# Opening of an adaLN attention block as one pipeline: modulation sums on DVE, two x tiles loaded earlier

### What does this kernel compute?

```python
def reference(x, c, w_in, w_out, rel_bias, lam_q1, ..., w_ada, b_ada, ln_g, ln_b):   # x 1x2048x1024, float32
    ada = jax.nn.silu(c) @ w_ada[layer] + b_ada[layer]
    shift, scale, gate = jnp.split(ada, 3, axis=-1)
    h = _layernorm(x) * (1.0 + scale[:, None]) + shift[:, None]
    proj = h @ w_in[layer]                       # q, k, v, gate of two head groups, and 8 forget columns
    ...
    ya = _diff_attention(aq, ak, av, rel_bias, lam, lam_init, diff_norm_g[layer])
    yb = _forgetting_attention(bq, bk, bv, log_f)
    y = jnp.concatenate([ya * jax.nn.silu(ag), yb * jax.nn.silu(bg)], axis=-1) @ w_out[layer]
    x = _layernorm_affine(DEEPNORM_ALPHA * x + gate[:, None] * y, ln_g[layer], ln_b[layer])
```

### Which lines change?

- The shift sums of the second half move from TensorE to DVE: shift and scale of that half are now summed in one DVE instruction 1024 wide. TensorE then turns both sums into columns with 8 small matmuls.
- Two tiles of chunk 1 of x are loaded ahead of the second half of `w_ada`, the other two behind it. DVE takes four of their eight half-tile statistics inside the loop over steps 0 to 3.
- The high part of `h` is made by ACT in all of chunk 0, and by DVE in all of chunks 1 to 3 (before: DVE in 4 steps of chunk 0 and 3 steps of each later chunk).
- Normalising is shared anew: of chunk 1 two tiles go to ACT, of chunks 2 and 3 three tiles each, between ACT's modulations.
- The low part of weight block 0 goes from DVE to POOL, and the forget logits of a chunk are transposed one step earlier (after step 3) and taken by DVE after step 7 instead of after step 5.

```diff
--- before.py
+++ after.py
@@ -348,16 +348,12 @@
             return x_slot(ch, j)[:, k // 4, (k % 4) * P:(k % 4 + 1) * P]
         def norm_on_dve(ch, j):
-            return ch > 0 or j < TPC // 2
+            return j < (TPC // 2 if ch < 2 else 1)
         def normalized(ch, on_dve):
             return sum(norm_on_dve(u, j) == on_dve for u in range(ch + 1) for j in range(TPC))
-        def shift_row(half):
-            return k_t[0:1, half * CH:(half + 1) * CH]
-
-        def scale_sum(half):
-            return k_t[:, (2 + half) * CH:(3 + half) * CH]
+        shift_row, scale_sum, both_sum = k_t[0:1, 0:CH], k_t[:, CH:2 * CH], k_t[:, 2 * CH:4 * CH]
@@ -402,7 +398,7 @@
         def hi_on_dve(t):
             ch, k = divmod(t, KT)
-            return k < KT // 2 if ch == 0 else k in (0, 2, 6)
+            return ch > 0
         def h_top(t):
@@ -416,7 +412,7 @@
         def w_lo_on_dve(b):
-            return b % 2 == 0 or b == 1
+            return b > 0 and (b % 2 == 0 or b == 1)
         def w_split(b):
@@ -466,8 +462,8 @@
         @block.sync
         def _(sp):
-            def load_x(ch):
-                for j in range(TPC):
+            def load_x(ch, tiles=range(TPC)):
+                for j in tiles:
                     t = ch * TPC + j
                     sp.dma_start(x_slot(ch, j), x[t * P:(t + 1) * P, :].rearrange("p (a b) -> p a b", a=KT if ch == NC - 1 else 2)).then_inc(x_in[t], 16)
@@ -488,8 +484,9 @@
             load_ada(0)
             load_block(0)
             sp.dma_start(early_sb[:, :], early_cols).then_inc(early_in, 16)
+            load_x(1, range(2))
             load_ada(1)
-            load_x(1)
+            load_x(1, range(2, TPC))
             load_x(2)
             sp.dma_start(sel_sb[:, :, :], selectors.rearrange("b (a n) -> b a n", a=NEAR // SEL)).then_inc(sel_in, 16)
@@ -499,7 +496,7 @@
                 sp.dma_start(rel_diag[at, i * A_HEADS:(i + 1) * A_HEADS], rel_bias).then_inc(sel_in, 16)
             load_block(1)
-            sp.wait_ge(ada_rows, 2)
+            sp.wait_ge(ada_rows, 1)
             sp.wait_ge(ada_acc, 2 * KT)
             load_x(3)
             for b in range(2, 4 * GROUPS):
@@ -574,6 +571,7 @@
             pool.wait_ge(bf_step, 2)
             pool.tensor_tensor(bf_w[:, :, LO_AT:BF_COLS], bf_raw, bf_w[:, :, 0:B_HEADS].bitcast(F32), ALU.subtract).then_inc(bf_ready, 1)
+            split_lo(0)
             for t in range(NC * KT):
                 if not lo_on_dve(t):
                     split_h(t)
@@ -724,40 +722,41 @@
                 act.wait_ge(ln_done, g + 1)
                 act.activation(rms_inv, rms_inv, ACT.Exp, scale=-0.5).then_inc(rms_ready, 1)
-            def normalize(ch):
+            def normalize(ch, tiles):
                 act.wait_ge(norm_ready, ch + 1)
-                for j in range(TPC):
+                for j in tiles:
                     if norm_on_dve(ch, j):
                         continue
                     act.activation(x_slot(ch, j), x_slot(ch, j), ACT.Identity, scale=rstd[:, j:j + 1], bias=mean_rstd[:, j:j + 1]).then_inc(xn_ready_a, 1)
             inverse_deviation(0)
-            normalize(0)
-            for half in range(2):
-                act.wait_ge(ada_rows, half + 1)
-                act.activation(shift_row(half), misc[half][0:1, :], ACT.Copy).then_inc(ada_copied, 1)
-                if half == 0:
-                    split_hi(0)
-                act.wait_ge(mod_ready, 2 * (half + 1))
-                if half == 0:
-                    for k in range(KT // 2):
-                        modulate(k)
+            normalize(0, range(TPC))
+            act.wait_ge(ada_rows, 1)
+            act.activation(shift_row, misc[0][0:1, :], ACT.Copy).then_inc(ada_copied, 1)
+            split_hi(0)
+            act.wait_ge(mod_ready, 2)
+            for t in range(NC * KT):
+                ch, k = divmod(t, KT)
+                if t == KT // 2:
                     act.wait_ge(lam_ready, 2)
                     act.activation(lam_sum[:, :], lam_sum[:, :], ACT.Exp).then_inc(lam_ready, 1)
-            for t in range(KT // 2, NC * KT):
-                ch, k = divmod(t, KT)
+                    act.wait_ge(mod_ready, 4)
                 modulate(t)
                 if not hi_on_dve(t):
                     top(t)
                 if ch == 0 and k == KT - 2:
                     inverse_deviation(1)
+                if ch == 0 and k == KT - 1:
+                    normalize(1, range(TPC))
                 if ch and k == 2:
                     if ch + 1 < NC:
                         inverse_deviation(ch + 1)
                     take_k(0, ch - 1)
                     take_z(ch - 1)
-                if ch == NC - 1 and k == 4:
+                if ch and ch + 1 < NC and 3 <= k < 2 + TPC:
+                    normalize(ch + 1, range(k - 2, k - 1))
+                if ch == NC - 2 and k == KT - 1:
                     split_hi(1)
             take_k(0, NC - 1)
             take_z(NC - 1)
@@ -934,7 +933,8 @@
                 half, k = divmod(n, KT)
                 dve.wait_ge(ada_in[n], 16)
-                total, src = scale_sum(half), w_ada_sb[:, half, k, 1, :]
+                total = both_sum if half else scale_sum
+                src = w_ada_sb[:, 1, k].rearrange("p s n -> p (s n)") if half else w_ada_sb[:, 0, k, 1, :]
                 if k:
                     dve.wait_ge(ada_acc, n)
                     ins = dve.scalar_tensor_tensor(total, src, silu_c[:, k:k + 1], total, ALU.mult, ALU.add)
@@ -965,17 +965,16 @@
             for n in range(KT):
                 sum_scale(n)
             modulation(0)
-            split_w_lo(0)
-            lambda_products()
             for k in range(KT // 2):
-                split_h(k)
                 sum_scale(KT + 2 * k)
                 sum_scale(KT + 2 * k + 1)
+                split_h(k)
+                half_stats(1, k)
+                if k == 0:
+                    lambda_products()
             lambdas()
-            half_stats(1, 0)
-            half_stats(1, 1)
             modulation(1)
-            for n in range(2, 2 * TPC):
+            for n in range(TPC, 2 * TPC):
                 half_stats(1, n)
             statistics(1)
             deviation(1)
@@ -1016,15 +1015,15 @@
                             half_stats(ch + 1, TPC + 2 * k + 1)
                         if k == 1:
                             statistics(ch + 1)
-                        if k == 3:
+                        if k == 2:
                             deviation(ch + 1)
                             normalize(ch + 1)
                     if ch + 2 < NC and k >= 4:
                         half_stats(ch + 2, k - 4)
-                    if k == 5:
+                    if ch == NC - 1 and k == 3:
+                        split_w_lo(1)
+                    if k == KT - 1:
                         take_z(ch - 1)
-                    if ch == NC - 1 and k == 5:
-                        split_w_lo(1)
             bias_tables()
             split_w_lo(2)
             take_z(NC - 1)
@@ -1312,10 +1311,9 @@
             def shift_step(n):
-                half, k = divmod(n, KT)
                 pe.wait_ge(ada_in[n], 16)
-                ins = pe.matmul(misc[half][0:1, :], silu_c[:, k:k + 1], w_ada_sb[:, half, k, 0, :], start=(k == 0), stop=(k == KT - 1))
-                if k == KT - 1:
+                ins = pe.matmul(misc[0][0:1, :], silu_c[:, n:n + 1], w_ada_sb[:, 0, n, 0, :], start=(n == 0), stop=(n == KT - 1))
+                if n == KT - 1:
                     ins.then_inc(ada_rows, 1)
             def modulation_columns(half):
@@ -1323,20 +1321,21 @@
                 if half == 0:
                     pe.wait_ge(ones_ready, 2)
                 pe.wait_ge(ada_acc, KT * (half + 1))
-                for j in range(TPC):
-                    at = KT + half * TPC + j
-                    pe.matmul(po[:, at:at + 1], scale_sum(half)[:, j * P:(j + 1) * P], ones[:, 0:1], start=True, stop=True)
-                pe.wait_ge(ada_copied, half + 1)
-                for j in range(TPC):
-                    at = half * TPC + j
-                    ins = pe.transpose(po[:, at:at + 1], shift_row(half)[:, j * P:(j + 1) * P], ones[0:1, 0:1])
+                sums_of = [(KT, scale_sum)] if half == 0 else [(0, both_sum[:, 0:CH]), (KT, both_sum[:, CH:2 * CH])]
+                for base, total in sums_of:
+                    for j in range(TPC):
+                        at = base + half * TPC + j
+                        ins = pe.matmul(po[:, at:at + 1], total[:, j * P:(j + 1) * P], ones[:, 0:1], start=True, stop=True)
+                if half == 0:
+                    pe.wait_ge(ada_copied, 1)
+                    for j in range(TPC):
+                        ins = pe.transpose(po[:, j:j + 1], shift_row[:, j * P:(j + 1) * P], ones[0:1, 0:1])
                 ins.then_inc(ada_cols, 1)
             for n in range(KT):
                 shift_step(n)
             for t in range(3):
                 transpose_x(t)
```

(7 more changed lines are left out.)

### What does the profiler show before the change?

One profiled execution on the slowest core, in us unless ns is written; L12 is line 12 of the kernel. 1 busy time (PEld: TensorE's weight loads), 2 busy tenths in 40 slices (PEclk: granted clock), 3 DMA queues, 4 the chain that ended last, 5 costly groups with the idle time before them and its releaser, 6 DMA issues.

```text
span 723.3 us, 10009 instructions; the slowest of 8 cores (717.0 to 723.3 us)
## 1 busy us (share of the span) xinstructions
PE 671.5 (93%) x3592; PEld 562.3 (78%) x3592; DVE 427.6 (59%) x936; ACT 251.7 (35%) x551; POOL 219.5 (30%) x303
## 2 busy tenths in 40 slices
PE   1696998999999999999999999999999999999793
PEld 0144676888988898889888988898889888988672
DVE  4468944556355635563657375836383638389977
ACT  1215773232324232423242334333333333347401
POOL 0004673041413131313131313231323132314842
PEclk9987998999999999999999999999999999999997
DMA  7995001000000000000000000000000000037131
GB/s 242 333 319 169 1 1 58 30 30 30 31 29 30 30 30 30 29 31 30 30 30 29 30 30 30 30 29 30 30 30 30 30 30 30 30 113 266 60 146 58
DMA packets 19778, 47.12 MB, mean 65 GB/s; under 512 B 1808, under 2 KB 6160, under 8 KB 19728
## 3 DMA queue, kind: packets, MB, share of 16 engines
q1 hardware_dynamic: 19728, 46.47, 19.4%
HBM read 45.42 MB, written 1.05 MB: 64 GB/s over the span
## 4 chain that ended last, share of the span: by engine, by line
PE 83%; DVE 6%; issue 4%; DMA 3%; ACT 2%; SPq 2%; POOL 1%; DVEq 0%; POOLq 0%; ACTq 0%
PE proj L1377 17%; PE proj L1379 17%; PE proj L1378 17%; PE st L1452 10%; PE po L1490 9%; DMA w_ada_sb<-in_w_ada 3%; PE misc L1475 2%; PE misc L1317 1%; PE st L1307 1%; POOL h_lo L567 1%; PE misc L1460 1%; PE po L1495 1%; SPq L486 1%; PE proj L1413 1%; ACT h_hi L658 1%
## 5 line engine op out<-in xcount | busy, mean ns | idle before, releaser
L1377 PE MATMUL proj<-h_hi,w_hi 128*128 128x512 f32 (+1 forms) x608 | 252.5, 415 | 0.0
L1379 PE MATMUL proj<-h_hi,w_lo 128*128 128x512 f32 (+1 forms) x608 | 225.4, 371 | 0.0
L1378 PE MATMUL proj<-h_lo,w_hi 128*128 128x512 f32 (+1 forms) x608 | 224.8, 370 | 0.0
L1379 PEld LDWEIGHTS proj<-h_hi,w_lo 128*128 128x128 f32 x608 | 115.0, 189 | 19.7
L1378 PEld LDWEIGHTS proj<-h_lo,w_hi 128*128 128x128 f32 x608 | 115.9, 191 | 13.4
L1377 PEld LDWEIGHTS proj<-h_hi,w_hi 128*128 128x128 f32 x608 | 115.7, 190 | 13.7 <-issue 0.2
L592 POOL TENSOR_TENSOR sums<-scores 128x256 f32<-128x256 f32 x15 | 11.1, 737 | 368.6 <-ACT scores L718 368.6
L599 POOL TENSOR_TENSOR sums<-scores,sums 128x224 f32<-128x224 f32 (+6 forms) x210 | 105.4, 502 | 23.6 <-POOL sums L599 0.4
L1452 PE MATMUL st<-q_pad,k_t 128*128 128x64 f32 (+7 forms) x512 | 93.0, 304 | 0.8 <-ACT q_pad L679 0.6
L1452 PEld LDWEIGHTS st<-q_pad,k_t 128*128 128x128 f32 x512 | 82.8, 190 | 12.0 <-ACT q_pad L679 0.7
L1120 DVE TENSOR_TENSOR scores<-scores,misc 128x512 f32<-128x512 f32 (+3 forms) x120 | 45.7, 449 | 62.5 <-PE misc L1469 62.5
(11 more groups left out here) (216 smaller groups left out, 838.9 us busy)
## 6 DMA issues: line engine op xcount, KB each, us to landing
w_raw<-in_w_blocks SPq DMA_DIRECT2D x32, 512.0 KB, 3.3
w_ada_sb<-in_w_ada SPq DMA_DIRECT2D x16, 512.0 KB, 17.0
early_hi<-in_x SPq DMA_DIRECT2D x8, 512.0 KB, 14.1
w_raw<-in_w_gate SPq DMA_DIRECT2D x8, 512.0 KB, 4.1
late_lo<-in_x SPq DMA_DIRECT2D x4, 512.0 KB, 9.2
late_lo<-in_w_out SPq DMA_DIRECT2D x4, 512.0 KB, 5.7
late_hi<-in_w_out SPq DMA_DIRECT2D x4, 512.0 KB, 7.0
y_t<-in_x SPq DMA_DIRECT2D x2, 512.0 KB, 19.7
```

The costliest lines, as they stand in the source:

```text
L1377: pe.matmul(out_ap, w_hi[:, b % 2, k, :], hi, start=(k == 0), stop=False)
L1378: pe.matmul(out_ap, w_hi[:, b % 2, k, :], lo, start=False, stop=False)
L1379: ins = pe.matmul(out_ap, w_lo[:, b % 2, k, :], hi, start=False, stop=(k == KT - 1))
```

### What were the times without the change?

| quantity | us |
|---|---|
| time, median of 3 runs (lowest, highest) | 725.67 (724.33, 726.01) |
| profiled execution: its own time / span of its slowest core (core 2) | 725.08 / 723.3 |
| PE busy (share of the span) | 671.5 (93%) |
| DVE / ACT / POOL busy | 427.6 / 251.7 / 219.5 |
| second half of the modulation ready (shift and scale add on DVE) | 53.7 |
| first transposes of chunks 2 and 3 begin | 79.91, 96.68 |
| an undisturbed step of chunk 1 (72.89 to 74.48, transposes and five matmuls) | 1.59 |
| copy of the last key chunk from its bank begins (opening over) | 118.32 |

### What happened to the run time?

| | before | after |
|---|---|---|
| time, median (lowest, highest), us | 725.67 (724.33, 726.01) | 718.42 (717.48, 718.78) |
| profiled execution, span of its slowest core, us | 723.3 (core 2) | 716.6 (core 3) |
| spans of the eight cores, lowest to highest, us | 717.0 to 723.3 | 713.5 to 716.6 |

A forecast was written before the change was run, and what follows sets the result against it. Time saved in the opening, ending near 119 us with TensorE full behind it, reaches the end; 64 us plus 48.7 us (chunks 16.5, 15.5, 16.7) = 112.7 us, 6.5 us less, so 719.2 us, range 714.5 to 723.5.

The forecast's parts named there:

- Up to chunk 1 nearly no gain: Before chunk 1's transposes: DVE gains some 6 us of sums, loses 3.2 us of high parts; the start stays near 64 us.
- a wide sum at 1.5 us: Second-half shift sums on DVE: an instruction 1024 wide takes about 1.5 us against 0.75 for 512, eight adding some 6 us.
- Chunk 1 at 64 us: Start of chunk 1's transposes: stays near 64 us (64.1 before), with the second modulation moving from 53.7 to about 54.5.
- The sum: Up to the end of chunk 3: 64 + 48.7 = 112.7 us, which is 6.5 us less, giving 719.2 us.
- end of the opening: The stretch before TensorE is full, ending near 119 us; time saved in it reaches the kernel's end.
- The 27 steps at 1.6 us: Behind the start of chunk 1: 27 steps with 3 us of extra TensorE work need 45 us, where 55 went before.
- The unfavourable case: DVE holds up TensorE for 18 us in each of two chunks, wider sums push chunk 1 to 66.5 us: about 727.5 us.
- The durations of the chunks: Chunks 1 to 3: 16.5 us, 15.5 us and 16.7 us for the rest, with DVE as the tight engine.
- busy for 16 us of chunk 1 and 13 of chunk 2: DVE's high parts, statistics, deviation and one tile make 16 us in chunk 1, 13 in chunk 2, crowded into their first three steps.
- ACT and DVE side by side: Steps behind the start of chunk 1: ACT and DVE make a step's two outputs side by side; no size of its own.
- the logits' copy at 2.6 us and over 1 us of clock: Near the opening's end: the copy no longer holds a high part, about 2.6 us, plus over 1 us of slow clock.

The follow-up runs named there:

- the early part alone: Kernel after with chunks 1 to 3 worked as in the kernel before, so only the changes up to the normalised chunk 1 are kept: 724.73 us, ratio 0.9986.
- the late part: Kernel before with only chunks 1 to 3 changed (high parts on DVE, normalising mostly on ACT, logits moved, weight block 1 earlier): 719.98 us, ratio 0.9919.

### Why was the prediction right, and which step missed?

The prediction was 719.2 us, and 718.42 was measured; the direction and the range (714.5 to 723.5) held. The sources of the gain were shared out wrongly, and part of the closeness is luck.

**The main cause.** A small copy of the forget logits on DVE (0.19 us) had an instruction behind it that TensorE was waiting for. (A chunk is 512 of the 2048 positions; a step is one of a chunk's eight slices of 128 features, counted from 0.) In the kernel before, this copy stood ahead of the high part of step 6 (the rounded main part of `h`, which the matmuls of that step need) in each of chunks 1 to 3, and waited for TensorE to transpose the logits, which it did behind the matmuls of step 4. Core 2 before, at the end of chunk 3: the modulation on ACT for that step, then what DVE had in its order behind the copy at 110.84 us:

```profile
108.11 0.79 ACT L654 ACTIVATE work<-st,shift,scale 128x512 f32<-128x512 f32 x1
...
111.17 1.22 DVE L912 TENSOR_TENSOR w_lo<-w_raw,w_hi 128x1024 fp32r<-128x1024 f32 x1
112.30 0.81 DVE L901 TENSOR_SCALAR h_hi<-st,scale,shift 128x512 fp32r<-128x512 f32 x1
```

DVE waited 7.92 us at the copy, then worked off the copy and the low part of weight block 1, and only then the high part: 3.4 us late (112.30 us, where its modulation was ready at 108.90). POOL's remainder of `h`, which the same matmuls need, came after it, and TensorE stood still for 2.35 us. With this copy moved behind the last high part, and its transposes one step ahead, and nothing else changed, the kernel took 720.23 us instead of 725.80; chunk 3 fell from 20.07 to 16.49 us. With this alone put back into the kernel after, the time rose from 718.42 to 722.82 us.

**Why so small a wait was worth 5.6 us.** Some 3.8 us are seen on the median core: 3.6 in chunk 3 and 0.25 in chunk 2. Of the 3.6, the late step is 2.6 (110.73 to 114.50 us on core 2, 3.77, where 1.15 is usual) and a second, smaller hold at the copy at 96.85 us is 0.7 (98.33 to 100.66 us, 2.33, where 1.6 is usual). Against that chunk 1 started 0.7 us later in the execution profiled, and the spans of the kernel with only the logits moved were 3.0 us shorter on the median core (720.05 to 717.02 us, over all its timed runs). The rest is in the slowest core, which sets the time. After the wait of 2.35 us TensorE went on at a granted clock of 0.68 on core 2 (110 to 120 us, in part at the level of 1.2 GHz), one of the eight of the profiled execution, and at 1.00 on the others; core 2 lost 1.6 us more in chunk 3 and 1.0 us more up to its first scores. With the early part alone it was three cores of eight. In the 32 cores profiled of the four kernels without this wait (or with only 1.21 us of it) it was none. The slowest core lay 3.9 us above the median core before, and 1.3 us with the logits moved. That the clock makes up all of this difference is argued from the profiled executions and was not measured in each timed run. The Trainium skill (TensorE: Matmul & The Clock Gate, What's actually happening) says that the gate sets the clock by how busy TensorE has been recently; the trace agrees so far that in the opening the clock fell to its lower level only behind a wait, and shows besides that the same wait does it on some cores only.

**Up to chunk 1 nearly no gain: right.** Its first transposes start at 61.64 us on the median core before and at 61.74 after. The prediction reckoned with the eight shift sums going from TensorE to DVE and put a wide sum at 1.5 us; it takes 1.28. What it had not seen is a gain at the front and a new wait behind it. The first half of the modulation is ready 2.0 us earlier (31.49 to 29.49), since TensorE no longer has the first sum of the second half ahead of it, for whose weights it waited 1.70 us on core 2 before:

```profile
31.26 1.02 PE L1317 MATMUL misc<-w_ada_sb,silu_c 128*1 128x512 f32 x2 [1.70 <-DMA w_ada_sb<-in_w_ada]
```

That gain is used up. DVE now waits itself for the first of these weights, which are loaded behind two tiles of x: 2.9 us on the median core, where it did not wait before. And its run from the first to the last sum of the second half takes 14.3 us, where it took 10.65. The timeline after, on core 3:

```profile
33.20 0.75 DVE L942 TENSOR_SCALAR k_t<-w_ada_sb,silu_c 128x1024 f32<-128x1024 f32 x1 [3.43 <-DMA w_ada_sb<-in_w_ada]
34.51 1.28 DVE L940 SCALAR_TENSOR_TENSOR k_t<-w_ada_sb,silu_c,k_t 128x1024 f32<-128x1024 f32 x1 [0.55 <-DMA w_ada_sb<-in_w_ada]
...
37.20 2.67 DVE L940 SCALAR_TENSOR_TENSOR k_t<-w_ada_sb,silu_c,k_t 128x1024 f32<-128x1024 f32 x2
...
44.77 2.66 DVE L940 SCALAR_TENSOR_TENSOR k_t<-w_ada_sb,silu_c,k_t 128x1024 f32<-128x1024 f32 x2
...
51.80 0.16 DVE L950 TENSOR_TENSOR shift<-po,columns_sb 128x4 f32<-128x4 f32 x1 [2.74 <-PE po L1328]
```

Between the two halves of the modulation lie 21.6 us, where 19.4 did. From the second modulation to chunk 1 it goes 0.45 us faster than before (10.47 to 10.02 us), which is the shared normalising: the kernels that leave it out keep 10.47. With the early part alone, the kernel took 724.73 us (ratio 0.9986, 0.9966 to 1.0005).

**Chunk 1 at 64 us: the number was off by 2.** It was read from core 2, the slowest core before, whose weights came late (its first modulation was ready at 33.6 us, and that of the median core at 31.5). After, the slowest start of the eight was 62.5 us.

**The sum: its parts do not all hold.** It took its 112.7 us from an end of the opening "near 119", to get 6.5 us less. The opening ended at 118.32 us, which gives 5.6 us less, or 720.05. What made up for it lies behind the opening, where the sum has no term: from its end to its first scores core 2 before lost another 1.0 us. The 27 steps at 1.6 us with 3 us of extra work make 46.2 us and not 45, but no total rests on that. The unfavourable case does not come to its 727.5 us: 66.5 us and chunks of 18, 18 and 16.7 end at 119.2 us, no later than before.

**The durations of the chunks: right, the reason for the first only in part.** 16.5, 15.5 and 16.7 us were predicted, 16.41, 15.56 and 16.50 were measured. DVE was to be busy for 16 us of chunk 1 and 13 of chunk 2; it was busy for 13.55 and 12.9 (medians). The queue at its start is there: on core 0 after, a high part began at 70.99 us, 1.2 us after its modulation, behind the deviation of the layer norm and one normalised tile, and TensorE later waited 0.63 us in that chunk. That this is all of the 0.9 us by which chunk 1 grew was not shown. In chunk 2 TensorE stood still for 1.3 us before and for 0.2 after.

**ACT and DVE side by side as a source of gain: this step failed.** The prediction priced the logits' copy at 2.6 us and over 1 us of clock, and left the rest of its 6.5 us, to which it gave no term of its own, to the work being shared between ACT and DVE. The copy alone was worth 5.6 us. With it out of the way the new split brought nothing that could be seen: chunks 1 to 3 worked as after, behind the old beginning, took 719.98 us, and the logits' move without the split 720.23. Stage by stage the split gives back what it takes: chunk 1 grew from 15.68 to 16.44 us, chunk 2 fell from 16.52 to 15.57, chunk 3 stayed (16.49, 16.51). Only with the logits left in their old place did the rest of the late part bring 1.9 us (724.73 to 722.82), 1.2 of them seen in chunk 3, where the low part of weight block 1 (1.22 us) no longer stood behind the copy. The high part costs 0.81 us on DVE and 0.77 on ACT, so moving it saves no engine time. The Trainium skill (VectorE: DVE Perf Modes, Why PSUM operands drop a tier) says that an operand in PSUM keeps an fp32 operation of DVE out of its faster modes; the trace agrees, since DVE takes 0.81 us for 512 elements from the transposes' bank and 0.80 us for 1024 from the x tiles in SBUF.

**What stays open.** 718.42 is 1.6 us below the 719.98 of the late part alone, and the early part alone gave 1.1 us, which its interval does not separate from nothing; neither difference was taken apart further. Nor was it tried which half of the logits' move does it, the earlier transposes or the later copy.

### What carries over to other kernels?

In an engine's order, look for an instruction that waits long and is not needed soon, and put it behind those that feed the critical engine. Its own row shows 0.2 us; only the idle time before it and the instruction queued behind it show the cost. Two changes that relieve the same wait cannot be priced apart by adding: here one was worth 1.9 us without the other and 0.2 with it. Measure a stage on every core before a change is credited to it, since the slowest core of one execution can be slow for a reason that the others do not share, here a clock that fell after a wait, or weights that came late.

### What did the runs show of the hardware that was not expected?

The same wait of TensorE, 2.35 us in the same place of the same program, is followed by half clock on one core and by full clock on the next. The stretch from 110 to 120 us of the kernel before, on core 2 and then on core 0 (clock 0.68 and 1.00):

```profile
110.00:120.00 10.00, 7.65 (x26) 4.98 (x25) 4.84 (x12) 2.17 (x5) 2.49 (x2) 0.68 0.16 52
```

```profile
110.00:120.00 10.00, 7.65 (x47) 5.65 (x46) 6.08 (x13) 2.62 (x5) 2.50 (x2) 1.00 0.14 52
```

PE is busy 7.65 us in both, but with 26 matmuls in one and 47 in the other. In part that is because core 0 had come to narrower matmuls; of equal ones, 512 columns wide, the next began 0.43 us after the last on core 2 (115.52 to 115.95 us) and 0.23 on core 0 (114.89 to 115.12). A busy share does not show a slow clock, the distance from start to start does. And the sums on DVE do not double with their width: 0.75 us for 512 elements, 1.28 us for 1024.
